# The start of an eight-core encoder layer in fp32r: order of the norms, the row sums and the first unit's output sums

**Profile.** How to read it: one execution, slowest core, us unless ns; L and a number is a source line. 1 busy time by engine, 2 the same in 40 slices (tenths; PEclk the granted TensorE clock), 3 DMA queues, 4 the chain that set the end, 5 groups by cost and what they waited for, 6 DMA issues and landing times.

```text
span 1075.9 us, 13533 instructions; the slowest of 8 cores (1062.8 to 1075.9 us)
## 1 busy us (share of the span) xinstructions
PE 1023.4 (95%) x4781; PEld 844.2 (78%) x4781; DVE 801.9 (75%) x1074; ACT 548.8 (51%) x851; POOL 195.5 (18%) x164
## 2 busy tenths in 40 slices
PE   4889999999999999999999999999989999999987
PEld 3668888888888888887888888888767789778765
DVE  5867667667766766665778888876977936989887
ACT  5643333333333333344444475755464645788776
POOL 2602112202212220220000000036253423000000
PEclk9899999999999999999999999999989999999999
DMA  7024334243333524389887664794145579999992
GB/s 234 4 69 117 90 98 127 78 112 115 105 82 108 135 71 114 104 255 267 277 255 221 192 212 155 211 256 145 46 118 164 149 175 314 318 324 316 324 332 111
DMA packets 128178, 185.62 MB, mean 173 GB/s; under 512 B 8842, under 2 KB 65216, under 8 KB 128112
## 3 DMA queue, kind: packets, MB, share of 16 engines
q1 hardware_dynamic: 119664, 154.50, 48.8%
q0 software_dynamic: 8448, 30.27, 8.8%
HBM read 159.83 MB, written 24.90 MB: 172 GB/s over the span
## 4 chain that ended last, share of the span: by engine, by line
PE 73%; DVE 13%; DMA 6%; ACT 4%; issue 3%; SPq 0%; DVEq 0%; ACTq 0%
PE acc L461 23%; PE acc L463 23%; PE acc L462 23%; DVE w_lo L447 3%; DMA w_raw<-ffn_w 2%; DVE keys L1557 2%; DMA down_raw<-ffn_w 2%; ACT w_hi L443 1%; DVE item_lo L872 1%; PE acc L1714 1%; DMA x_in<-x 1%; PE acc L1708 1%; PE acc L2250 1%; DMA w_raw<-u_dram 1%; PE acc L764 1%
## 5 line engine op out<-in xcount | busy, mean ns | idle before, releaser
L447 DVE TENSOR_TENSOR w_lo<-w_raw,w_hi 128x1024 fp32r<-128x1024 f32 x134 | 172.1, 1307 | 42.1 <-ACT w_hi L443 40.9
L443 ACT ACTIVATE w_hi<-w_raw 128x1024 fp32r<-128x1024 f32 x150 | 156.5, 1057 | 72.3 <-PE acc L463 37.4
L461 PE MATMUL acc<-S_hi,item_hi 128*128 128x512 f32 x352 | 137.6, 391 | 0.2 <-DVE S_lo L689 0.2
L463 PE MATMUL acc<-S_hi,item_lo 128*128 128x512 f32 x352 | 137.2, 390 | 0.0
L462 PE MATMUL acc<-S_lo,item_hi 128*128 128x512 f32 x352 | 137.2, 390 | 0.0
L461 PE MATMUL acc<-item_hi 128*128 128x512 f32 x308 | 121.1, 393 | 2.2 <-DVE item_lo L872 2.2
L463 PE MATMUL acc<-item_hi,item_lo 128*128 128x512 f32 x308 | 120.6, 391 | 0.0
L462 PE MATMUL acc<-item_lo,item_hi 128*128 128x512 f32 x308 | 120.4, 391 | 0.0
L872 DVE TENSOR_TENSOR item_lo<-item_f,item_hi 128x512 fp32r<-128x512 f32 x88 | 75.9, 862 | 59.2 <-ACT item_hi L857 59.2
L461 PE MATMUL acc<-A_hi,item_hi 128*128 128x512 f32 x264 | 104.7, 397 | 5.2 <-ACT p_x L997 3.8
L857 ACT ACTIVATE item_hi<-down_raw 128x512 fp32r<-128x512 f32 x110 | 67.1, 626 | 77.4 <-PE acc L463 63.8
(11 more groups left out here) (364 smaller groups left out, 2092.4 us busy)
## 6 DMA issues: line engine op xcount, KB each, us to landing
w_raw<-ffn_w SPq DMA_DIRECT2D x66, 512.0 KB, 13.9
w_raw<-w_in SPq DMA_DIRECT2D x46, 512.0 KB, 6.1
quarter<-ffn_w SPq DMA_DIRECT2D x88, 256.0 KB, 4.9
down_raw<-ffn_w SPq DMA_DIRECT2D x88, 256.0 KB, 5.5
down_raw<-hid_dram SPq DMA_DIRECT2D x77, 256.0 KB, 4.3
hid_dram<-hid_sum POOLq DMA_DIRECT2D x11, 1024.0 KB, 6.1
hid_dram<-hid_f POOLq DMA_DIRECT2D x11, 512.0 KB, 3.2
x_in<-x SPq DMA_DIRECT2D x8, 512.0 KB, 11.4
```

Of the source, the lines that this page charges most:

```text
L443: nc.scalar.activation(w_hi[:, b % SPLIT, :], w_raw[raw_slot(b)][:, :], ACT.Copy).then_inc(whi_ready, 1)
L447: nc.vector.tensor_tensor(w_lo[:, b % SPLIT, :], w_raw[raw_slot(b)][:, :], w_hi[:, b % SPLIT, :].bitcast(F32), ALU.subtract).then_inc(wlo_ ...
L461: nc.tensor.matmul(acc, a_hi, b_hi, start=first, stop=False, skip_group_check=more)
L463: return nc.tensor.matmul(acc, a_lo, b_hi, start=False, stop=last, skip_group_check=more)
```

**Timings so far.**

| what | value |
|---|---|
| median of 3 runs | 1076.39 us |
| the profiled execution | 1077.71 us, span of its slowest core 1075.9 us |
| spans of the 8 cores | 1062.8 to 1075.9 us |
| TensorE busy | 1023.4 us (95%) |
| VectorE, ScalarE, GpSimd busy | 801.9, 548.8, 195.5 us |
| chain that ended last | PE 73%, DVE 13%, DMA 6%, ACT 4%, issue 3% |
| TensorE busy from 30 to 60 us | 25.52 us (6.68, 9.76 and 9.08) |
| TensorE busy from 60 to 80 us | 16.21 us (7.60 and 8.61) |
| TensorE busy from 80 to 120 us | 40.00 us |

**Task.**

```python
def rms_norm(x, g):
    xf = x.astype(jnp.float32)
    y = xf * lax.rsqrt(jnp.mean(xf * xf, axis=-1, keepdims=True) + RMS_EPS)
    return (y * g.astype(jnp.float32)).astype(x.dtype)

def swiglu(x, w1, w2):
    z = x @ w1
    return (jax.nn.silu(z[..., :FFN_HIDDEN]) * z[..., FFN_HIDDEN:]) @ w2

h = h + MACARON * rms_norm(swiglu(rms_norm(h, ffn1_norm_pre[i]), ffn1_w1[i], ffn1_w2[i]), ffn1_norm_post[i])
# then the token mixer (attention and mLSTM), a second such feed-forward step and a gated embedding
```

**Patch.** On ScalarE and VectorE the norms of blocks 6 and 7 stand right behind that of block 5. GpSimd issues the two small loads of convolution weights after its first three sums, makes S1 and S3 of all blocks, then S4 (VectorE did that before), and then T4. The turns have a new order; 13 instead of 10 stand between P2 and P5, 3 instead of 4 between P5 and P7, 2 instead of 4 between P7 and P6. The turn of the convolution weights stands ahead of P3 of unit 0 instead of behind it. VectorE adds P6 and then P3 and P4 of unit 0 each at its own place in the queue, ahead of the sums T3, T2 and T4 of unit 1, and ScalarE copies P1 of unit 1 and does the gates of unit 0 ahead of the later splits.

```diff
 TURNS = [(x, b) for b in range(4) for x in ("A11", "A12")] + \
-    [("A22", 0), ("S1", 0), ("A22", 1), ("S1", 1), ("S3", 0), ("A22", 2), ("S1", 2), ("S3", 1), ("A22", 3), ("S1", 3),
-     ("S3", 2), ("S3", 3)] + [(x, b) for x in ("S2", "S4") for b in range(4)]
+    [("A22", 0), ("S1", 0), ("S3", 0), ("A22", 1), ("S1", 1), ("A22", 2), ("S3", 1), ("A22", 3), ("S1", 2), ("S3", 2),
+     ("S1", 3), ("S2", 0), ("S2", 1), ("S3", 3), ("S2", 2), ("S2", 3)] + [("S4", b) for b in range(4)]
...
@@ start_act
             norm(5)
-            keep(8, 9)
+            norm(6)
+            norm(7)
             p1_keep(act, 0)
-            keep(9, 10)
-            norm(6)
-            keep(10, 13)
-            norm(7)
+            keep(8, 15)
             item_hi_act(act, 2)
-            keep(13, 20)
-            item_hi_act(act, 3)
+            keep(15, 18)
...
+            item_hi_act(act, 3)
+            keep(18, 23)
+            item_hi_act(act, 4)
             p5_keep(act, 0)
-            item_hi_act(act, 4)
-            keep(20, 24)
+            keep(23, 26)
+            item_hi_act(act, 5)
             p7_keep(act, 0)
-            item_hi_act(act, 5)
-            keep(24, 28)
+            keep(26, 28)
             item_hi_act(act, 6)
@@ start_dve
             norm(5)
-            rest(8, 10)
             norm(6)
-            rest(10, 13)
             norm(7)
+            rest(8, 12)
+            s2(0)
+            rest(12, 15)
+            s2(1)
             item_lo_dve(dve, 2)
-            rest(13, 15)
-            s2(0)
-            rest(15, 17)
-            s2(1)
-            rest(17, 20)
+            rest(15, 18)
+            s2(2)
+            rest(18, 19)
             item_lo_dve(dve, 3)
-            s2(2)
             s2(3)
-            rest(20, 24)
+            rest(19, 23)
             item_lo_dve(dve, 4)
-            for b in range(4):
-                s4(b)
-            rest(24, 28)
+            rest(23, 26)
+            item_lo_dve(dve, 5)
+            rest(26, 28)
+            item_lo_dve(dve, 6)
@@ start_pool
             unit_sums(pool, nc.gpsimd, 0, SUMS[:3])
+            pool.dma_start(vec_rows[0:KD, :], ...).then_inc(vecs_in, 16)
+            pool.dma_start(vec_rows[KD:KD * (TAPS + 1), :], ...).then_inc(vecs_in, 16)
             for b in range(4):
                 s1(b)
                 s3(b)
-                if b == 1:
-                    unit_sums(pool, nc.gpsimd, 0, SUMS[3:])
+            for b in range(4):
+                s4(b)
+            unit_sums(pool, nc.gpsimd, 0, SUMS[3:])
@@ ffn1_pe
             product_pe(pe, 0, "P2")
-            start_turns(pe, 10, 20)
+            start_turns(pe, 10, 23)
             product_pe(pe, 0, "P5")
-            start_turns(pe, 20, 24)
+            start_turns(pe, 23, 26)
             product_pe(pe, 0, "P7")
-            start_turns(pe, 24, 28)
-            for product in FIRST_ORDER[4:]:
-                product_pe(pe, 0, product)
+            start_turns(pe, 26, 28)
+            product_pe(pe, 0, "P6")
+            product_pe(pe, 0, "P4")
+            pe.wait_ge(vecs_in, 32)
+            pe.wait_ge(ulo0, len(TURNS))
+            nc.tensor.transpose(VEC_ACC, vec_rows[:, :], ...).then_inc(vecs_turned, 1)
+            product_pe(pe, 0, "P3")
@@ ffn1_act
-            for u in range(UNITS):
+            for i in range(4):
+                item_hi_act(act, PRODUCTS + i)
+            p1_keep(act, 1)
+            item_hi_act(act, PRODUCTS + 4)
+            gates_act_unit(act, 0, 0)
+            gates_act_unit(act, 0, 1)
+            item_hi_act(act, PRODUCTS + 5)
+            for u in range(1, UNITS):
...
@@ ffn1_dve
-            for u in range(UNITS):
+            outs(0)
+            lo(PRODUCTS)
+            outs_x(0)
+            sums(1, SUMS[:1])
+            lo(PRODUCTS + 1)
+            lo(PRODUCTS + 2)
+            dve.wait_ge(vecs_turned, 1)
+            nc.vector.tensor_copy(vecs[:, :], VEC_ACC).then_inc(vecs_ready, 1)
+            lo(PRODUCTS + 3)
+            outs_halves(0)
+            outs_last(0)
+            sums(1, SUMS[1:3])
+            lo(PRODUCTS + 4)
+            sums(1, SUMS[3:])
+            lo(PRODUCTS + 5)
+            for u in range(1, UNITS):
...
```

More of the change, by code:

```diff
@@ L696, in s2 @@
                 nc.vector.tensor_tensor(lower, s1_f[:, b, :], lower, ALU.subtract).then_inc(s24_made, 1)
[L698 to L702, removed]
             dve.wait_ge(gain_in, 16)
@@ L745, in s3, with s4 @@
                 nc.gpsimd.tensor_tensor(lower, x_in[:, b, 0:HALF], lower, ALU.subtract).then_inc(s13_made, 1)
+            def s4(b):
+                pool.wait_ge(s24_made, b + 1)
+                pool.wait_ge(turned0, turned_before("A12", b))
+                upper = x_in[:, b, HALF:D]
+                nc.gpsimd.tensor_tensor(upper, upper, x_in[:, b, 0:HALF], ALU.subtract).then_inc(s13_made, 1)
             unit_sums(pool, nc.gpsimd, 0, SUMS[:3])
+            pool.dma_start(vec_rows[0:KD, :], t["conv_b"].rearrange("a (k p) -> (a k) p", p=P)).then_inc(vecs_in, 16)
+            pool.dma_start(vec_rows[KD:KD * (TAPS + 1), :], t["conv_w"].rearrange("a c (k p) -> (a c k) p", p=P)
+                           ).then_inc(vecs_in, 16)
             for b in range(4):
@@ L758, in start_turns @@
                                "S1": (s13_made, 2 * b + 1), "S3": (s13_made, 2 * b + 2), "S2": (s24_made, b + 1),
-                               "S4": (s24_made, b + 5)}[x]
+                               "S4": (s13_made, 9 + b)}[x]
                 pe.wait_ge(made, count)
@@ L800, in ffn1_pe @@
             product_pe(pe, 0, "P2")
-            start_turns(pe, 10, 20)
+            start_turns(pe, 10, 23)
             product_pe(pe, 0, "P5")
-            start_turns(pe, 20, 24)
+            start_turns(pe, 23, 26)
             product_pe(pe, 0, "P7")
-            start_turns(pe, 24, 28)
-            for product in FIRST_ORDER[4:]:
-                product_pe(pe, 0, product)
+            start_turns(pe, 26, 28)
[3 more added lines that the diff above has]
+            pe.wait_ge(ulo0, len(TURNS))
+            nc.tensor.transpose(VEC_ACC, vec_rows[:, :], ident[0:KD * (TAPS + 1), 0:KD * (TAPS + 1)]
+                                ).then_inc(vecs_turned, 1)
+            product_pe(pe, 0, "P3")
             def down_step(step):
@@ L824, in down_step @@
                 mm.then_inc(f1_done, 1)
[L826 to L829, removed]
             for u in range(1, UNITS):
@@ L1023, in ffn1_act @@
         def ffn1_act(act):
-            for u in range(UNITS):
+            for i in range(4):
[6 more added lines that the diff above has]
+            for u in range(1, UNITS):
                 ahead = PRODUCTS * (u + 1)
-                if u:
+                if u > 1:
                     p1_keep(act, u)
-                    item_hi_act(act, PRODUCTS * u + 6)
+                item_hi_act(act, PRODUCTS * u + 6)
                 item_hi_act(act, ahead)
-                if u:
-                    p5_keep(act, u)
+                p5_keep(act, u)
                 for i in range(1, 4):
                     item_hi_act(act, ahead + i)
-                if u:
-                    p7_keep(act, u)
+                p7_keep(act, u)
                 item_hi_act(act, ahead + 4)
@@ L1060, in outs_x @@
             def outs_x(u):
-                par = u % 2
                 dve.wait_ge(*left_done(u, "P6"))
@@ L1064, in outs_x, with outs_halves @@
                 nc.vector.tensor_tensor(p1_x[:, :], p1_x[:, :], bank_of(u, "P6"), ALU.add).then_inc(f1_out, 1)
+            def outs_halves(u):
+                par = u % 2
                 dve.wait_ge(*out_done(u, OUT_X))
@@ L1098, in sums @@
                     unit_sums(dve, nc.vector, u, names)
-            for u in range(UNITS):
+            outs(0)
[14 more added lines that the diff above has]
+            for u in range(1, UNITS):
                 ahead = PRODUCTS * (u + 1)
-                if u == 0:
-                    lo(5)
                 lo(PRODUCTS * u + 6)
                 lo(ahead)
[L1106 to L1110, removed]
+                halves(u - 1)
                 sums(u + 1, SUMS[:1])
@@ L1117, in ffn1_dve @@
                 outs_x(u)
+                outs_halves(u)
                 lo(ahead + 4)
@@ L2505, in _ @@
             start_pool(pool)
-            pool.dma_start(vec_rows[0:KD, :], t["conv_b"].rearrange("a (k p) -> (a k) p", p=P)).then_inc(vecs_in, 16)
-            pool.dma_start(vec_rows[KD:KD * (TAPS + 1), :], t["conv_w"].rearrange("a c (k p) -> (a c k) p", p=P)
-                           ).then_inc(vecs_in, 16)
             pool.dma_start(sinks[:, :], t["attn_sink"].to_broadcast([P, AH])).then_inc(small_in, 16)
```

**Predicted.** TensorE bounds the kernel, waiting for turned rows to about 50 us and unit 0's output sums at 71, fully busy from 80 to 120. Savings of 1.0 + 2.3 + 5.1 - 0.7 = 7.7 us give 1068.7 us, 8 in 10 within 1066.0 to 1072.5.

**Effect.** The kernel needs nearly the same time, 0.27% less.

The changed kernel took 1073.38 us in the median of 15 runs, the kernel before beside it 1076.39 us; the ratio is 0.9973 (95% interval 0.9962 to 0.9984). By the ratio that is 2.9 us less, where 7.7 us less was forecast. The profiled execution took 1074.80 us with a span of 1072.3 us on its slowest core.

A forecast was written before the change was run, and what follows sets the result against it.

The forecast's parts named there:

- the hand-over: From unit 0 to unit 1 on TensorE: 5.1 us saved less 0.7 us of new wait, 4.4 us in all.
- the start: Unit 0 up to its end: P5 1.0 us earlier and 2.3 us through S4, 3.3 us in all.
- The norms start before 28 and 31 us: Norms of blocks 6 and 7 start before 28 and 31 us instead of 30.49 and 35.16, x having landed.
- VectorE then does about 15 operations of 0.6 us, so P5 of unit 0 starts at about 41 us, 1.0 us earlier: VectorE ahead of P5, without its old gaps: P5 at about 41 us instead of 41.95, 1 us saved.
- sentence on the slower outcome: GpSimd, sharing VectorE's memory path, needs over 2 us per operation, delaying P5, P4 and hand-over: about 1080 us; slower, 0.03.
- S4 on GpSimd costs nothing and frees P6: 2.3 us: Unit 0: VectorE sheds 2.49 us, GpSimd ends S4 near 43 us, P6 stops waiting; about 2.3 us saved.
- The output sums start as products end, so P2 of unit 1 no longer waits: 5.1 us: Hand-over: P2's 3.79 us wait goes, its first six matmuls take 1.4 us instead of 2.70; 5.1 us saved.
- A new wait of 0.7 us: Hand-over: unit 2's first quarter loads late and ScalarE's copy of P5 stands behind its split; perhaps 0.7 us lost.

**Why the prediction was wrong.**

The direction was right, and the gaps that closed were the ones it named; the size was not: 7.7 us forecast, 2.9 us measured. The main cause is the hand-over from unit 0 to unit 1. The change takes away TensorE's wait of 3.79 us ahead of the second product of unit 1 and puts one of 2.67 us ahead of the third, again with six matmuls at the lower clock behind it (2.70 us instead of about 1.4) on the slowest core. Moving VectorE's two gated products of unit 0 ahead of three splits, in the changed kernel alone, cut that wait to 0.37 us and the four products P1, P5, P2 and P3 of unit 1 from 15.11 to 11.52 us. In the traces the hand-over fell 3.1 us short of its forecast (1.3 instead of 4.4 us), the start 1.2 us (2.1 instead of 3.3 us).

- **The norms start before 28 and 31 us.** Right: 27.79 and 29.99 us instead of 30.49 and 35.16.
- **VectorE then does about 15 operations of 0.6 us, so P5 of unit 0 starts at about 41 us, 1.0 us earlier.** The count was right, the length wrong. From the end of the last norm (32.04) to the end of the last split ahead of P5 (43.2) it took 11.2 us, and P5 started at 43.74, later than before (41.95); counted from block 5's norm it came 1.5 us later. The norms of blocks 6 and 7 took 2.10 and 2.13 us and three operations 1.20, 1.75 and 1.18 us; with GpSimd's S1, S3 and S4 cut to 8 columns the norms took 1.28 us and the three operations 0.68 to 0.69, and P5 came 2.7 us earlier after block 5's norm. The prediction had this price in its sentence on the slower outcome, on GpSimd's side, but not in its sum on VectorE's. The operations with a PSUM operand kept their 0.68 us beside GpSimd, and the ends of the two engines' instructions alternate (28.8, 29.9, 31.0, 32.1 us). The Trainium skill, "SBUF — State Buffer", section "SBUF: two separate sides", says that a VectorE instruction with two SBUF inputs and a GpSimd one that reads SBUF exclude each other at a shared port pair: whichever starts first holds it for its whole instruction. The trace agrees with that rule, by these alternating ends.
- **S4 on GpSimd costs nothing and frees P6: 2.3 us.** Right. S4 ended at 46.5 us and T4 at 47.7, some 3 us later than forecast, but before they were needed, and from P5 on TensorE ran without a gap. From the start of P7 to that of P6 it took 3.64 instead of 6.13 us, 2.5 us less. The start as a whole gave 2.1 us: to the loss of 1.5 us ahead of P5 and this 2.5 us come 0.4 us for one turn less between P5 and P7 and 0.7 us because P5 ran at the full clock in this profile (2.82 us) and partly at the lower one before (3.55 us). That last part was not forecast and is luck.
- **The output sums start as products end, so P2 of unit 1 no longer waits: 5.1 us.** P2 did not wait, and the reason given is enough for that: with the new order of sums, copies and gates alone in the kernel before, and the turn of the convolution weights left late, P2 did not wait either. But the diff holds a second remedy for the same wait, which the prediction did not price. VectorE had stood idle for 4.94 us until it could copy the turned convolution weights, with the sums and splits for unit 1 behind that copy in its queue, and the diff moves the turn ahead of P3. With the turn alone moved in the kernel before, P2 waited 1.07 us, the four products took 13.37 instead of 16.40 us and the kernel 0.9952 of its time (0.9924 to 0.9979). With the new order alone they took 15.80 us on one core and 13.9 to 18.4 us over four, beside 16.4 to 17.7 over the eight cores of the kernel before, so the traces show no clear gain; in time that kernel took 1162.09 us beside 1163.27 for the kernel before.
- **A new wait of 0.7 us, for ScalarE's copy of P5 behind the load of unit 2's first quarter.** This is the step that failed most: the term of 0.7 us measured 2.67 us of wait and 1.3 us at the lower clock behind it, 4.0 us in all, on the slowest core; all eight cores had the wait (2.66 to 3.10 us) and five of them the lower clock. The right copy was named with the wrong condition. That load was no hindrance: ScalarE split the quarter at 67.55 us without waiting for it. The copy also waits until unit 0's second gated product has read the buffer, and that product stood behind three splits in VectorE's queue and ended at 70.24 us. With the early turn in place and the old order kept, the waits were 1.07 and 0.85 us and the four products took 13.37 us: there the new order costs 1.7 us.

The sum as measured on the slowest cores: 2.1 us from the start and 1.3 us from the hand-over. The latter can be read as 3.0 us for the early turn less 1.7 us for the new order behind it, or as 0.6 us for the new order and 0.7 us for the turn after it; the two overlap and do not add up by themselves. That makes 3.4 us by the traces and 2.9 by the ratio, and the time's own interval (1.7 to 4.1 us) holds both. How far the start alone shows in the time stays open: the changed kernel with the old order of the hand-over had a ratio of 0.9971, interval 0.9922 to 1.0021, and on the slowest core of its profile P5 ran at the lower clock for nine of twelve matmuls, which took the start's gain away (36.87 us from block 5's norm to unit 1, against 34.54).

**What to carry to other kernels.**

When a wait is removed from a chain, list every condition of the next instruction that takes its place, the buffer it overwrites included, and find where the last reader of that buffer stands in its engine's queue; here one pair of instructions three places too late held 3.6 us, 2.3 of them the wait and 1.3 the lower clock behind it. An engine that is idle at the head of its queue for something unimportant (a copy of some convolution weights) delays all that stands behind it: its idle time is worth reading even where the engine isn't the bottleneck. When work is moved to GpSimd or pushed together in time, price VectorE's operations with two SBUF inputs as they are beside a busy GpSimd (here up to 1.2 and 1.75 us), not by their own length (0.68 us). When two edits of one change work on the same wait, measure each alone: here their gains did not add up.

**What the runs showed of the hardware.**

VectorE's busy time can hold blocked time: 10.00 of 10.00 us busy from 30 to 40 us in the changed kernel, 8.24 with GpSimd's sums cut short, where it did 15 instructions instead of 12 in that time. And a gap of the same length did not always cost the clock, even within one profile. On the slowest core of the changed kernel the six matmuls behind a wait of 2.67 us ran at the lower level (1.2 GHz), and so it was on four more cores. On core 5 none did behind a wait of 2.66 us, and the first six took 1.46 us instead of 2.70 (69.16 to 70.62):

```profile
69.16 0.47 PE L461 MATMUL acc<-S_hi,item_hi 128*128 128x512 f32 x1 [2.66 <-ACT p_c L1007]
```

The four products from P1 to P3 took 15.1 to 15.4 us on the five cores and 13.8 to 14.2 us on the other three. P5 of unit 0 took 2.82, 3.55 and 4.77 us on the slowest cores of three profiles (the changed kernel, the one before, and the changed one with the old order of the hand-over). So the clock alone spreads such a stretch by up to 2 us, as much as parts of this change are worth.
